# One change in three places: bias table written from 8 partitions, bias columns loaded once, TensorE's feed-forward steps in a loop

## The chip, the cores and the metric

The kernel runs on one core of a Trainium2 chip. The metric is the device time of one execution in microseconds (us); lower is better. In one core, TensorE (PE) multiplies matrices, ScalarE (ACT), VectorE (DVE) and GpSimd (POOL) do elementwise work, and SyncE (SP) issues the transfers here. Transfers run on 16 DMA engines. The on-chip memory (SBUF) has 128 partitions.

## What is computed

One hybrid decoder layer on 256 tokens of width 2048, in float32. Every weight matrix is read once from DRAM, so some 322 MB are read for one execution. The part of the reference that the change touches:

```
tbl = rel_bias.T                       # 8 heads x 32 buckets
s   = q @ k.T * scale + tbl[:, t5_bucket(rel)]     # rel = query position - key position
...
h2 = rmsnorm(x, g_pre_ffn)
u  = causal_dwconv(h2 @ w_up, conv_w, conv_b)      # 2048 -> 2 x 5632
u_gate, u_val = split(u, 2)
f  = (gelu(u_gate) * u_val) @ w_down               # 5632 -> 2048
x  = x + rmsnorm(f, g_post_ffn)
```

The bias of one head depends on `rel` alone. A row of 384 numbers per head therefore holds it all, and row p of the head's 128 x 256 table is that row shifted by p.

## The kernel before

**Weights.** A weight matrix comes in quads of four chunks, each chunk 512 KB into `wraw[:, c]` (c = 0 to 3). ACT rounds a chunk to `whi` (L484), DVE writes the remainder to `wlo` (L699), and TensorE multiplies both: the products high x high, high x low and low x high (L1101 to L1103 in `chunk_t`, L1127 to L1129 in `chunk_w`) add up in PSUM. There are 592 chunks. SP loads chunk c of the next quad when `lo_done` says that DVE is done with the one before it (L259, L269). ACT writes `whi[:, c]` again when `pe_done` says that TensorE has used it (L483). So the three engines and the queue go round in a ring, in an order fixed in the code of each engine.

**The start.** SP issues the input x, the first quad of columns (`mq`, quad 0), the input mem, small rows, the bias columns (L306), a one-hot matrix (L308), and quads 1 and 2. TensorE multiplies `rel_bias` (33 rows with the masked row) by the one-hot matrix (L1224); with the bias columns repeated 16 times, the result has 128 rows, row 8b + h being the row of head h. DVE copies it to `arena` (L764). SP waits for that (`s_rbc`, L316), writes the rows to a DRAM scratch (L317, 1024 rows of 1536 bytes: each of the 128 partitions 8 times), then issues quad 3 (L319), waits for the scratch (`s_scr`, L320), reads the scratch back shifted (L321, 1024 rows of 1024 bytes) as the tables that attention adds, and goes on to the loop of the memory keys (`mk`, L323). ACT takes chunks 0 and 1 of quad 3, the gates (L532), chunks 2 and 3, and then `tiles_hi` of mem (L511); DVE follows it in the same order, with one eviction (L712) between chunks 2 and 3, and then `tiles_lo` of mem (L742). TensorE runs chunk 0 of quad 3, two transposes of mem that need the first tiles of `tiles_lo` (L1192, by the wait at L1189), and the rest of quad 3. GpSimd waits for `s_scr` too (L414).

**The feed-forward part.** `w_up` and `w_down` are taken in 11 steps. A step has four quads of `w_up` (16 chunks, 384 matmuls of 256 columns) and two of `w_down` (8 chunks, 96 matmuls of 512 columns). TensorE does the `w_up` part of step s + 1 ahead of the `w_down` part of step s. ACT, DVE and SP run these steps in hardware loops (L669, L1054, L386), TensorE's code has ten steps written out one behind the other (L1433). Its other stages are partly loops of two or four trips with two quads in each (L1174, L1245, L1370, L1404).

Of the kernel before, what the change touches and what calls it, by code (L numbers as in the profile page):

```python
# [19 lines left out]
F32 = mybir.dt.float32  # L20
# [5 lines left out]
P = 128  # L26
S = 256
# [5 lines left out]
EPS = 1e-6  # L33
HEADS, GROUPS, DH = 8, 2, 128
HPG = HEADS // GROUPS
COPIES = 128 // HEADS
CB, CS = 32, 16
NC = (S - CB) // CS + 1
NC0 = (P - CB) // CS + 1
# [3 lines left out]
BUCKETS, MAXD = 32, 128  # L43
MASKED = -1e30
REL = 384
STEPS = FF // 512
# [17 lines left out]
Q0, G0 = {}, {}  # L64
# [15 lines left out]
A_MERGED, A_GATE = 0, 8192  # L80
# [7 lines left out]
W_RB = 1408  # L88
# [38 lines left out]
def build(nc, x, mem, w_in, cmp_pe_k, cmp_w1_k, cmp_w2_k, cmp_pe_v, cmp_w1_v, cmp_w2_v, rel_bias,  # L127
# [3 lines left out]
    with ctx:  # L131
# [12 lines left out]
        arena = sb("arena", [P, 12288])  # L144
        tables = sb("tables", [P, 2048])
        work = sb("work", [P, 2560])
# [16 lines left out]
        ps = [ctx.enter_context(nc.psum_tensor(f"bank{i}", [P, 512], F32)) for i in range(8)]  # L163
# [13 lines left out]
        s_pe2, s_oh, s_tab, s_tab2 = sem("w2_in"), sem("onehot_in"), sem("bias_tables_in"), sem("retention_tables_in")  # L177
        s_gpost = sem("post_gain_in")

        s_half, s_neg, s_pad = sem("half_const"), sem("masked_row"), sem("pads_zero")  # L180
# [5 lines left out]
        s_vt, s_ve, s_rbc, s_scr = sem("vectors_transposed"), sem("vectors_out"), sem("bias_row_out"), sem("bias_stored")  # L186
# [66 lines left out]
        def _(sp):  # L253
# [45 lines left out]
            for k in range(3):  # L299
# [3 lines left out]
            sp.dma_start(work[0:CB, 5 * P:6 * P], cmp_pe_k[0]).then_inc(s_rows2, 16)  # L303
            sp.dma_start(work[0:CB, 6 * P:7 * P], cmp_pe_v[0]).then_inc(s_rows2, 16)
            sp.dma_start(stack[:, :], c_stack[:, :]).then_inc(s_oh, 16)
            sp.dma_start(work[0:BUCKETS, W_RB:W_RB + P].rearrange("r (b h) -> r b h", b=COPIES),  # L306
                         rel_bias[:, :].unsqueeze(1).to_broadcast([BUCKETS, COPIES, HEADS])).then_inc(s_oh, 16)
            sp.dma_start(work[0:BUCKETS + 1, 1024:1024 + REL], c_onehot[:, :]).then_inc(s_oh, 16)  # L308
            sp.dma_start(wgr[:, :, :], rows(w_in, 0, C_NG, 24, KT)).then_inc(s_wg, 16)
            sp.dma_start(w2[:, 0], cmp_w2_k[0].rearrange("(k p) n -> p k n", p=P)).then_inc(s_pe2, 16)  # L310
# [3 lines left out]

            quad(2, lambda c: rows(w_in, 4 * c, C_MQ + 2 * GW))
            sp.wait_ge(s_rbc, 1)  # L316
            sp.dma_start(bass.AP(scratch.tensor, 0, [[REL, P], [P * REL, P // COPIES], [1, REL]]),  # L317
                         arena[:, A_GATE:A_GATE + REL].unsqueeze(1).to_broadcast([P, P // COPIES, REL])).then_inc(s_scr, 16)
            quad(3, lambda c: rows(w_in, 4 * c, C_MQ + 3 * GW))  # L319
            sp.wait_ge(s_scr, 16)  # L320
            sp.dma_start(tables[:, :].rearrange("p (h n) -> p h n", h=HEADS),  # L321
                         bass.AP(scratch.tensor, P - 1, [[HEADS * REL - 1, P], [REL, HEADS], [1, S]])).then_inc(s_tab, 16)
            loop(Q0["mk"], 2, 2, cols(w_mem_kv[:, :, :], 0))  # L323
            loop(Q0["mv"], 2, 2, wide_cols(w_mem_kv[:, :, :], MH * MD), into_wide)
            loop(Q0["nq"], 2, 2, cols(w_in, C_NQ))
# [69 lines left out]
        @block.gpsimd  # L395
        def _(pool):
            nc.gpsimd.memset(half, -0.5).then_inc(s_half, 1)
            pool.wait_ge(s_half, 1)
            nc.gpsimd.memset(work[BUCKETS:BUCKETS + 1, W_RB:W_RB + P], MASKED).then_inc(s_neg, 1)
            pool.wait_ge(s_neg, 1)  # L400

            for n, pad in enumerate((r_hi[:, 8 * S:], r_lo[:, 8 * S:], wg[:, 48 * KT:])):
                nc.gpsimd.memset(pad.bitcast(F32), 0.0).then_inc(s_pad, 1)
                pool.wait_ge(s_pad, n + 1)

            def rstd(n):

                pool.wait_ge(s_var, n + 1)
                nc.gpsimd.tensor_tensor(st[:, 4:6], st[:, 2:4], half.to_broadcast([P, 2]), ALU.pow).then_inc(s_rstd, 1)

            rstd(0)
            rstd(1)

            pool.wait_ge(s_scr, 16)  # L414
            for b in range(2):
                pool.wait_ge(evac[b], G0["mk"] // 2)
            nc.gpsimd.tensor_copy(work[:, W_MS:W_MS + 512], arena[:, A_MQ:A_MQ + 512]).then_inc(m_qst, 1)
            for b in range(2):
                pool.wait_ge(evac[b], G0["nq"] // 2)

            def values(m):
                pool.wait_ge(m_qst, m + 1)

                pool.wait_ge(m_o, m + 1)
                nc.gpsimd.tensor_copy(work[:, W_MVS:W_MVS + 512], arena[:, bass.ds(512 * m + A_MV, 512)]).then_inc(m_vst, 1)

            with pool.Fori(0, MH - 1) as m:
                values(m)

                pool.wait_ge(m_s, m + 1)  # L430
                pool.wait_ge(m_vst, m + 1)
                nc.gpsimd.tensor_copy(work[:, W_MS:W_MS + 512], arena[:, bass.ds(512 * m + (A_MQ + 512), 512)]).then_inc(m_qst, 1)
            values(MH - 1)

            pool.wait_ge(s_bkl, 2)
            with pool.Fori(0, HEADS) as h:

                pool.wait_ge(a_s, h + 1)
                nc.gpsimd.tensor_copy(work[:, W_QS:W_QS + S], arena[:, bass.ds(S * h + A_NQ, S)]).then_inc(a_st, 1)

            pool.wait_ge(s_tab2, 16)
            pool.wait_ge(a_o, HEADS)
            pool.wait_ge(s_swap, 32)

            def qk(src):
                return src.rearrange("p (a n) -> p a n", a=2)

            def rotate(r):
                qr, turned = work[:, W_QR:W_QR + 512], work[:, W_RT:W_RT + 512]
                nc.gpsimd.tensor_tensor(qk(qr), qk(arena[:, A_RQ:A_RQ + 2048])[:, :, bass.ds(S * r, S)], qk(tables[:, 0:512]),  # L450
                                        ALU.mult).then_inc(r_c, 1)
                nc.gpsimd.tensor_tensor(qk(turned), qk(arena[:, A_RSW:A_RSW + 2048])[:, :, bass.ds(S * r, S)], qk(tables[:, 512:1024]),
                                        ALU.mult).then_inc(r_c, 1)

                pool.wait_ge(r_c, 2 * r + 2)
                nc.gpsimd.tensor_tensor(qr, qr, turned, ALU.add).then_inc(r_q, 1)

            def head_rstd(r):
                pool.wait_ge(r_v, r + 1)
                nc.gpsimd.tensor_tensor(st[:, 44:46], st[:, 42:44], half.to_broadcast([P, 2]), ALU.pow).then_inc(r_rs, 1)  # L460

            rotate(0)
            with pool.Fori(0, RH - 1) as r:
                pool.wait_ge(r_q, r + 1)
                pool.wait_ge(r_i, r + 1)
                rotate(r + 1)
                head_rstd(r)
            head_rstd(RH - 1)
            rstd(2)
            rstd(3)  # L470

            pool.wait_ge(s_trl, 3 * KT // 2)
            nc.gpsimd.memset(arena[:, A_M:A_M + 4096], 0.0).then_inc(s_f0, 1)
            rstd(4)
# [212 lines left out]
        def _(dve):  # L687
            V = nc.vector
# [72 lines left out]
            V.tensor_copy(conv[:, :, :].rearrange("p a n -> p (a n)"), ps[2][:, 0:352])  # L761
            V.tensor_copy(peT[:, :, :].rearrange("p a n -> p (a n)"), ps[3][:, 0:64]).then_inc(s_ve, 1)
            dve.wait_ge(s_vt, 3)
            V.tensor_copy(arena[:, A_GATE:A_GATE + REL], ps[4][:, 0:REL]).then_inc(s_rbc, 1)  # L764
            dve.wait_ge(s_gp, 1)
            V.tensor_copy(work[0:48, W_SIG:W_SIG + S], ps[7][0:48, 0:S]).then_inc(s_gc, 1)

# [10 lines left out]
            for i in range(2):  # L778
                q = Q0["mv"] + 2 * i
# [8 lines left out]
            with dve.Fori(0, 2) as i:  # L788
                ch.enter(i, 2)
                for j in range(2):  # L790
                    m, q = 2 * i + j, 2 * i + (Q0["nq"] + j)
# [34 lines left out]
            for m, (kind, n) in enumerate(MIX):  # L826
                q, b = Q0["mix"] + m, (G0["mix"] + n) % 2
# [25 lines left out]
            for g, (ph, base) in enumerate((("rqk", A_RQ), ("rv", A_RV))):  # L853
                with dve.Fori(0, 2) as i:
                    ch.enter(i, NSA_LINKS * 2)
                    for j in range(2):
                        h, q = 2 * i + (HPG * g + j), 2 * i + (Q0[ph] + j)
# [35 lines left out]
            for i in range(2):  # L893
                q = Q0["rg"] + 2 * i
# [15 lines left out]
            with dve.Fori(0, 2) as i:  # L910
                ch.enter(i, RET_LINKS * 2)
                for j in range(2):
                    r, q = 2 * i + j, 2 * i + (Q0["bg0"] + j)
# [30 lines left out]
            for n in range(3):  # L944
# [7 lines left out]
                with dve.Fori(0, 2) as i:  # L952
                    ch.enter(i, (0, 8, 4)[n])
                    for j in range(2):
                        for b in range(2):
                            q, k = 2 * i + (Q0[f"br{n}"] + j), 4 * i + (2 * j + b)
# [27 lines left out]
            for i in range(4):  # L984
                q = Q0["wo"] + 2 * i
# [68 lines left out]
            with dve.Fori(0, (STEPS - 1) // 2) as i:  # L1054
                ch.enter(i, 16)
                for u in range(2):
                    q = 12 * i + (Q0["ffn"] + 6 * u)
# [32 lines left out]
        def _(pe):  # L1090
            T = nc.tensor
# [124 lines left out]
            for k in range(KT):  # L1216
# [4 lines left out]

            pe.wait_ge(s_oh, 48)
            pe.wait_ge(s_neg, 1)
            T.matmul(ps[4][:, 0:REL], work[0:BUCKETS + 1, W_RB:W_RB + P],  # L1224
                     work[0:BUCKETS + 1, 1024:1024 + REL], start=True, stop=True).then_inc(s_vt, 1)

            def gates_to_tokens():
# [74 lines left out]
            for m, (kind, n) in enumerate(MIX):  # L1302
                q, g = Q0["mix"] + m, G0["mix"] + n
# [109 lines left out]

            def up_quads(q, s):
                for n in range(4):
                    if s == 0 and n == 0:
                        transpose_tiles(M, 2, range(4))
                        quad(chunk_t, q, 0, up_group(s), H, {0: lambda: transpose_tiles(M, 2, (4, 5)),
                                                            1: lambda: transpose_tiles(M, 2, (6, 7))}, tiles_ready=(s_trl, KT))
                        continue  # L1420
                    quad(chunk_t, q + n, n % 2, up_group(s) + n // 2, H)

            def down(q, s, u):


                pe.wait_ge(s_al, s + 1)
                for n in range(4):
                    pe.wait_ge(s_dn, 8 * s + (2 * n + 2))
                    for k in range(2):
                        chunk_w(q + n // 2, 2 * (n % 2) + k, 2 + 2 * (n % 2), *YR, 4 * u + 2 * k, k == 0, k == 1)  # L1430

            up_quads(Q0["up0"], 0)
            for s in range(STEPS - 1):  # L1433
                q = Q0["ffn"] + 6 * s
                up_quads(q, s + 1)
                down(q + 4, s, s % 2)
            down(Q0["dn"], STEPS - 1, 0)


# [51 lines left out]
```

## Time and profile before

| | |
|---|---|
| median of 3 runs | 1792.09 us (1791.97 to 1792.09) |
| the profiled execution | 1792.09 us, of which the span from first to last instruction is 1790.1 us |
| TensorE busy | 1743.8 us, 97% of the span |
| VectorE, ScalarE, GpSimd busy | 1057.0, 786.9, 40.9 us |
| DMA | 327.88 MB, mean 183 GB/s |
| mean granted TensorE clock | 0.993 |

A matmul's busy time overlaps that of the next one, and so a busy TensorE is one that always has a matmul in flight. The time is TensorE's work plus what it spends with nothing to do. Times in the views are microseconds from the start of the span. "SPq" stands for SP's issuing of a transfer, which is not the transfer itself.

### The profile page before, as it was taken

The page shows a single profiled execution, that of the slowest core. Times are in us where ns is not written, and L with a number is a line of the kernel's source. Part 1 is how long each engine was busy: PE and PEld are TensorE (multiplying, and loading weights), DVE is VectorE, ACT ScalarE, POOL GpSimd, SP SyncE. Part 2 cuts the span into 40 slices and gives each one's busy share as a digit, 9 for nine tenths or more (in the row PEclk, how much of TensorE's full clock was granted, in tenths as well). Part 3 has the DMA queues.
Part 4 walks back from the last instruction along what each step waited for, and adds up shares of the span by engine and source line. Part 5 has one row for each costly group of instructions (what it writes and reads, how often), then busy time and mean ns, then how long its engine had stood idle before and what let it go on. Part 6 is the DMA issues. An engine that isn't in the chain of part 4 may idle for free.

```text
span 1790.1 us, 32746 instructions
## 1 busy us (share of the span) xinstructions
PE 1743.8 (97%) x12681; PEld 1659.8 (93%) x12681; DVE 1057.0 (59%) x1321; ACT 786.9 (44%) x1004; POOL 40.9 (2%) x47
## 2 busy tenths in 40 slices
PE   7999999999999999999999799999999999999997
PEld 6998999999899999999998599999999999999995
DVE  5644566666475444454465666666666666666666
ACT  5533345444333334334444445444444444444443
POOL 0000000000030000000000000000000000000000
PEclk9999999999999999999999899999999999999998
DMA  8755459435655566565566545556555656655653
GB/s 254 226 180 178 134 165 286 150 121 149 207 158 164 183 182 183 193 197 179 171 220 211 173 152 179 189 188 188 189 182 184 188 187 187 188 183 185 188 185 119
DMA packets 283016, 327.88 MB, mean 183 GB/s; under 512 B 12727, under 2 KB 241192, under 8 KB 282408
## 3 DMA queue, kind: packets, MB, share of 16 engines
q1 hardware_dynamic: 282920, 326.47, 58.1%
q8 instruction: 76, 1.25, 0.3%
q14 instruction: 20, 0.16, 0.0%
HBM read 321.71 MB, written 3.67 MB: 182 GB/s over the span
## 4 chain that ended last, share of the span: by engine, by line
PE 95%; DVE 2%; DMA 1%; issue 1%; ACT 1%; SPq 0%; POOL 0%; DVEq 0%; ACTq 0%; POOLq 0%
PE bank L1101 21%; PE bank L1103 21%; PE bank L1102 21%; PE bank L1127 8%; PE bank L1128 8%; PE bank L1129 8%; PE bank L1114 1%; PE bank L1116 1%; PE bank L1115 1%; DMA wraw<-in_w_in 1%; DVE arena L1004 0%; PE bank L1192 0%; ACT whi L484 0%; PE bank L1255 0%; PE bank L1357 0%
## 5 line engine op out<-in xcount | busy, mean ns | idle before, releaser
L699 DVE TENSOR_TENSOR wlo<-wraw,whi 128x1024 fp32r<-128x1024 f32 x592 | 728.4, 1235 | 597.0 <-ACT whi L484 596.0
L484 ACT ACTIVATE whi<-wraw 128x1024 fp32r<-128x1024 f32 x592 | 625.6, 1060 | 887.6 <-PE bank L1103 621.8
L1101 PE MATMUL bank<-h_hi,whi 128*128 128x256 f32 x2688 | 765.5, 285 | 0.5 <-DVE h_lo L742 0.3
L1103 PE MATMUL bank<-h_hi,wlo 128*128 128x256 f32 x2688 | 761.1, 283 | 0.0
L1102 PE MATMUL bank<-h_lo,whi 128*128 128x256 f32 x2688 | 761.0, 283 | 0.0
L1101 PEld LDWEIGHTS bank<-h_hi,whi 128*128 128x128 f32 x2688 | 516.4, 192 | 2.5 <-issue 1.1
L1102 PEld LDWEIGHTS bank<-h_lo,whi 128*128 128x128 f32 x2688 | 516.5, 192 | 0.6
L1103 PEld LDWEIGHTS bank<-h_hi,wlo 128*128 128x128 f32 x2688 | 516.3, 192 | 0.0
L1127 PE MATMUL bank<-whi,r_hi 128*128 128x512 f32 x352 | 137.1, 389 | 0.0
L1128 PE MATMUL bank<-wlo,r_hi 128*128 128x512 f32 x352 | 137.1, 389 | 0.0
L1129 PE MATMUL bank<-whi,r_lo 128*128 128x512 f32 x352 | 136.9, 389 | 0.0
L1101 PE MATMUL bank<-m_hi,whi 128*128 128x256 f32 x384 | 108.7, 283 | 0.0
L1102 PE MATMUL bank<-m_lo,whi 128*128 128x256 f32 x384 | 108.7, 283 | 0.0
L1103 PE MATMUL bank<-m_hi,wlo 128*128 128x256 f32 x384 | 108.7, 283 | 0.0
L1024 DVE SCALAR_TENSOR_TENSOR work<-bank,conv,work 128x254 f32<-128x254 f32 (+1 forms) x176 | 76.5, 476 | 5.8
L1129 PEld LDWEIGHTS bank<-whi,r_lo 128*128 128x128 f32 x352 | 66.1, 188 | 13.8
L1127 PEld LDWEIGHTS bank<-whi,r_hi 128*128 128x128 f32 x352 | 66.1, 188 | 13.5
L1128 PEld LDWEIGHTS bank<-wlo,r_hi 128*128 128x128 f32 x352 | 66.1, 188 | 13.3
L1127 PE MATMUL bank<-whi,m_hi 128*128 128x512 f32 x192 | 74.8, 390 | 2.0 <-issue 2.0
L1128 PE MATMUL bank<-wlo,m_hi 128*128 128x512 f32 x192 | 74.7, 389 | 0.0
L1129 PE MATMUL bank<-whi,m_lo 128*128 128x512 f32 x192 | 74.7, 389 | 0.0
L1101 PEld LDWEIGHTS bank<-m_hi,whi 128*128 128x128 f32 x384 | 73.7, 192 | 0.0
(210 smaller groups left out, 1596.2 us busy)
## 6 DMA issues: line engine op xcount, KB each, us to landing
wraw<-in_w_in SPq DMA_DIRECT2D x200, 512.0 KB, 3.5
wraw<-in_w_up SPq DMA_DIRECT2D x176, 512.0 KB, 4.5
wraw<-in_w_down SPq DMA_DIRECT2D x88, 512.0 KB, 3.6
wraw<-in_w_mem_kv SPq DMA_DIRECT2D x32, 512.0 KB, 4.5
wraw<-in_w_o SPq DMA_DIRECT2D x32, 512.0 KB, 4.4
wraw<-in_w_br_mem SPq DMA_DIRECT2D x16, 512.0 KB, 3.4
wraw<-in_w_br_nsa SPq DMA_DIRECT2D x16, 512.0 KB, 3.4
wraw<-in_w_br_ret SPq DMA_DIRECT2D x16, 512.0 KB, 3.4
```

What stands on the lines that cost most here:

```text
L484: nc.scalar.activation(whi[:, c], wraw[:, c], ACT.Copy).then_inc(hi_done, 1)
L699: V.tensor_tensor(wlo[:, c], wraw[:, c], whi[:, c].bitcast(F32), ALU.subtract).then_inc(lo_done, 1)
L1024: e = V.scalar_tensor_tensor(y, bank(j, t)[:, 0:S - d], conv[:, tap, bass.ds(4 * s + (44 * j + 2 * a + t), 1)], y, ALU.mult, ALU.add)
L1101: T.matmul(o, wh, xh, start=first and k == 0 and t == 0, stop=False, skip_group_check=True)
L1102: T.matmul(o, wh, xl, start=False, stop=False, skip_group_check=True)
L1103: e = T.matmul(o, wl, xh, start=False, stop=last and k == CK - 1, skip_group_check=True)
L1114: T.matmul(o, xh, wh, start=first and k == 0 and t == 0, stop=False, skip_group_check=True)
L1115: T.matmul(o, xh, wl, start=False, stop=False, skip_group_check=True)
L1116: e = T.matmul(o, xl, wh, start=False, stop=last and k == CK - 1, skip_group_check=True)
L1127: T.matmul(o, xh, vh[:, k, :], start=first and k == 0, stop=False)
L1128: T.matmul(o, xh, vl[:, k, :], start=False, stop=False)
L1129: e = T.matmul(o, xl, vh[:, k, :], start=False, stop=last and k == 1)
```

## The change

The bias columns are loaded once, as 32 x 8 numbers. The one-hot product then has 8 rows, one per head. They are written to the scratch by a transfer that reads 8 partitions and repeats each 128 times. The scratch has the head as its outer dimension, and the reading back follows that layout. TensorE's ten written-out feed-forward steps become a hardware loop of five trips with two steps in each.

```
-            sp.dma_start(work[0:BUCKETS, W_RB:W_RB + P].rearrange("r (b h) -> r b h", b=COPIES),
-                         rel_bias[:, :].unsqueeze(1).to_broadcast([BUCKETS, COPIES, HEADS])).then_inc(s_oh, 16)
+            sp.dma_start(work[0:BUCKETS, W_RB:W_RB + HEADS], rel_bias[:, :]).then_inc(s_oh, 16)
...
             sp.wait_ge(s_rbc, 1)
-            sp.dma_start(bass.AP(scratch.tensor, 0, [[REL, P], [P * REL, P // COPIES], [1, REL]]),
-                         arena[:, A_GATE:A_GATE + REL].unsqueeze(1).to_broadcast([P, P // COPIES, REL])).then_inc(s_scr, 16)
+            sp.dma_start(scratch[:, :, :], arena[0:HEADS, A_GATE:A_GATE + REL].unsqueeze(1).to_broadcast([HEADS, P, REL])).then_inc(s_scr, 16)
             quad(3, lambda c: rows(w_in, 4 * c, C_MQ + 3 * GW))
             sp.wait_ge(s_scr, 16)
             sp.dma_start(tables[:, :].rearrange("p (h n) -> p h n", h=HEADS),
-                         bass.AP(scratch.tensor, P - 1, [[HEADS * REL - 1, P], [REL, HEADS], [1, S]])).then_inc(s_tab, 16)
+                         bass.AP(scratch.tensor, P - 1, [[REL - 1, P], [P * REL, HEADS], [1, S]])).then_inc(s_tab, 16)
...
-            nc.gpsimd.memset(work[BUCKETS:BUCKETS + 1, W_RB:W_RB + P], MASKED).then_inc(s_neg, 1)
+            nc.gpsimd.memset(work[BUCKETS:BUCKETS + 1, W_RB:W_RB + HEADS], MASKED).then_inc(s_neg, 1)
...
-            V.tensor_copy(arena[:, A_GATE:A_GATE + REL], ps[4][:, 0:REL]).then_inc(s_rbc, 1)
+            V.tensor_copy(arena[0:HEADS, A_GATE:A_GATE + REL], ps[4][0:HEADS, 0:REL]).then_inc(s_rbc, 1)
...
-            T.matmul(ps[4][:, 0:REL], work[0:BUCKETS + 1, W_RB:W_RB + P],
+            T.matmul(ps[4][0:HEADS, 0:REL], work[0:BUCKETS + 1, W_RB:W_RB + HEADS],
                      work[0:BUCKETS + 1, 1024:1024 + REL], start=True, stop=True).then_inc(s_vt, 1)
...
-                    if s == 0 and n == 0:
+                    if isinstance(s, int) and n == 0:
...
             up_quads(Q0["up0"], 0)
-            for s in range(STEPS - 1):
-                q = Q0["ffn"] + 6 * s
-                up_quads(q, s + 1)
-                down(q + 4, s, s % 2)
+            with pe.Fori(0, (STEPS - 1) // 2) as i:
+                for u in range(2):
+                    q = 12 * i + (Q0["ffn"] + 6 * u)
+                    up_quads(q, 2 * i + (u + 1))
+                    down(q + 4, 2 * i + u, u)
             down(Q0["dn"], STEPS - 1, 0)
...
-    scratch = nc.dram_tensor("bias_rows", (P, HEADS, REL), F32).ap()
+    scratch = nc.dram_tensor("bias_rows", (HEADS, P, REL), F32).ap()
```

## Rows read from the trace of the kernel before

**Rows 1.** The page, busy time of the span's whole length.

```profile
PE 1743.8 (97%) x12681; PEld 1659.8 (93%) x12681; DVE 1057.0 (59%) x1321; ACT 786.9 (44%) x1004; POOL 40.9 (2%) x47
```

**Rows 2.** Windows: busy time by engine, granted clock, DMA share, GB/s.

```profile
20.00:30.00 10.00, 10.00 (x87) 10.00 (x87) 7.35 (x13) 5.14 (x10) 0.00 (x0) 1.00 1.17 266
30.00:40.00 10.00, 10.00 (x85) 10.00 (x84) 6.61 (x7) 4.65 (x5) 0.00 (x0) 1.00 0.74 227
1028.60:1777.00 748.40, 748.23 (x5295) 706.93 (x5295) 473.31 (x572) 346.25 (x405) 3.52 (x1) 1.00 0.57 180
```

**Rows 3.** Timeline of SP's transfer issues, 49 to 76 us.

```profile
49.25 0.37 SPq L317 DMA_DIRECT2D bias_rows<-arena  x1
49.67 4.46 SPq L260 DMA_DIRECT2D wraw<-in_w_in  x4
55.85 0.37 SPq L321 DMA_DIRECT2D tables<-bias_rows  x1
59.93 15.02 SPq L270 DMA_DIRECT2D wraw<-in_w_mem_kv  x6
```

**Rows 4.** Timeline of ACT, 49 to 71 us; in brackets the idle time before.

```profile
57.44 1.06 ACT L484 ACTIVATE whi<-wraw 128x1024 fp32r<-128x1024 f32 x1 [8.84 <-DMA wraw<-in_w_in]
58.96 1.06 ACT L484 ACTIVATE whi<-wraw 128x1024 fp32r<-128x1024 f32 x1 [0.46 <-DMA wraw<-in_w_in]
...
61.82 1.06 ACT L484 ACTIVATE whi<-wraw 128x1024 fp32r<-128x1024 f32 x1 [1.71 <-DMA wraw<-in_w_in]
63.30 1.06 ACT L484 ACTIVATE whi<-wraw 128x1024 fp32r<-128x1024 f32 x1 [0.41 <-DMA wraw<-in_w_in]
```

**Rows 5.** Chain that ended last, 46 to 78 us: start, length, what.

```profile
51.63 10.17 DMA wraw<-in_w_in
61.82 1.07 ACT whi L484
62.92 1.23 DVE wlo L699
64.14 0.60 DVE arena L712
64.75 1.13 DVE wlo L699
65.88 1.58 DVE m_lo L742 x4
67.50 0.66 PE bank L1192 x4
```

**Rows 6.** Transfers by line: count, KB of one, median us from issue to landing.

```profile
bias_rows<-arena SPq DMA_DIRECT2D x1, 1536.0 KB, 6.6
...
arena<-arena SPq DMA_DIRECT2D x2, 512.0 KB, 6.5
...
w<-in_cmp_w_v SPq DMA_DIRECT2D x1, 128.0 KB, 2.7
```

**Rows 7.** Windows of 1 us while the scratch is written, and while halves swap (L339).

```profile
51.00:52.00 1.00, 1.00 (x10) 0.87 (x9) 1.00 (x3) 0.00 (x0) 0.00 (x0) 1.00 1.04 358
52.00:53.00 1.00, 1.00 (x10) 0.96 (x9) 1.00 (x3) 0.00 (x0) 0.00 (x0) 1.00 1.03 353
...
426.00:427.00 1.00, 1.00 (x11) 1.00 (x10) 0.00 (x0) 1.00 (x6) 0.00 (x0) 1.00 1.15 246
427.00:428.00 1.00, 1.00 (x10) 1.00 (x10) 0.00 (x0) 1.00 (x7) 0.00 (x0) 1.00 1.00 254
```

**Rows 8.** Windows around TensorE's long idle time ahead of the feed-forward part.

```profile
1016.00:1020.00 4.00, 0.00 (x0) 0.00 (x0) 3.81 (x4) 2.38 (x5) 0.00 (x1) 0.51 0.02 5
1020.00:1025.00 5.00, 0.08 (x1) 0.09 (x2) 4.08 (x7) 2.20 (x4) 0.69 (x1) 0.50 0.34 91
1025.00:1030.00 5.00, 4.82 (x22) 4.45 (x23) 4.25 (x10) 3.35 (x8) 0.00 (x0) 0.53 0.54 223
1030.00:1035.00 5.00, 5.00 (x45) 5.00 (x44) 1.71 (x5) 1.57 (x4) 0.00 (x0) 1.00 0.01 3
```

**Rows 9.** TensorE's instruction queue from 1028 to 1777 us: packets, MB, share.

```profile
q8 instruction: 42, 0.69, 0.4%
```

**Rows 10.** The same queue from 784 to 876 us, inside loops of TensorE.

```profile
q8 instruction: 1, 0.02, 0.1%
```

**Rows 11.** Timeline of TensorE around a return of the `mk` loop.

```profile
99.43 0.28 PE L1102 MATMUL bank<-m_lo,whi 128*128 128x256 f32 x1
99.55 0.28 PE L1103 MATMUL bank<-m_hi,wlo 128*128 128x256 f32 x1
99.67 0.28 PE L1101 MATMUL bank<-m_hi,whi 128*128 128x256 f32 x1
99.79 0.28 PE L1102 MATMUL bank<-m_lo,whi 128*128 128x256 f32 x1
```

**Rows 12.** All instructions of L1101 that read mem: count, ns, first and last start.

```profile
L1101 PE MATMUL bank<-m_hi,whi x384: 283/283/283, 76.6 to 785.6; 128*128 128x256 f32 x192
```

More of the change, by code:

```diff
@@ L35 @@
 HPG = HEADS // GROUPS
-COPIES = 128 // HEADS
 CB, CS = 32, 16
```

## The prediction

> **What bounds the kernel now.** I read the page first, for the engine that is never free. TensorE has work in flight for 1743.8 us of 1790.1 [rows 1], and in the feed-forward part for 748.23 us of 748.40 [rows 2]. So the time is TensorE's work plus its few gaps: whatever makes TensorE idle is added to the time in full, and whatever only moves another engine or the queue costs nothing. The change touches two places, the bias write at about 50 us and the feed-forward part from 1028 us on. For each I looked for what stands between it and TensorE.
>
> At 50 us I read the chain that ended last. It runs through a load of weights: issued at 51.63, landed 10.17 us later, then ACT, DVE and the first tiles of mem, and TensorE starts its transposes at 67.50 [rows 5]. This load is chunk 2 of quad 3. SP issues it right behind the scratch write of 49.25 [rows 3], and ACT shows what that does: it stood idle for 8.84 us until chunk 0 was there at 57.44, then took chunk 1 at 58.96, chunk 2 at 61.82 and chunk 3 at 63.30 [rows 4]. The scratch write took 6.6 us to land [rows 6], that is until 55.85, which is also when SP got past its wait and issued the tables [rows 3]. The loads wait their turn behind the write, and the chain says that there is no slack left: a later chunk 2 is a later TensorE.
>
> **The write from 8 partitions.** Before, 1024 x 1536 bytes = 1.57 MB move at 353 to 358 GB/s [rows 7], so 4.4 to 4.6 us of transfer in a landing time of 6.6, and 2.0 us of start and end. The same bytes are written after, but they are read out of 8 partitions instead of 128. No row shows such a transfer, and so I bound it. Lower end: the number of source partitions does not matter, 4.6 us. Next: if each of the 8 partitions is served by one DMA engine, half of the 16 work, at 355 / 2 = 177 GB/s: 8.9 us. Upper end: the nearest row for few partitions is the swap of halves, two transfers that each read 64 partitions and write the other 64. With the DMA share at 1.00 to 1.15 they moved 246 and 254 GB/s, where 128 partitions gave 353 to 358 [rows 7]. The engines were as busy and moved less, so the partitions had become the limit. In proportion, 8 partitions of those 64 would give 250 / 8 = 31 GB/s and 1.57 MB would take 50 us. I take 30 us, the middle of 8.9 and 50: the swap is the only row that speaks of the partitions, and it speaks for a loss beyond halving the engines, but 64 to 8 is a long way for a straight line.
>
> The Trainium skill weighs this too. "SBUF — State Buffer", section "Door 1: The DMA port swizzle", says that a transfer's rate goes by how many of 16 ports its partitions reach, about 27 GB/s each, and that partitions 0 to 3 and 4 to 7 have one port each. By the page the write would run at some 54 GB/s, 29 us, and the sum below would be 27 us instead of 28 (an estimate from the page's figure). The trace agrees with its direction in the swap's 246 to 254 GB/s [rows 7].
>
> What the 30 us do: the write lands at 49.25 + 2.0 + 30 = 81 us instead of 55.85, 25.4 later. Chunks 0 to 3 of quad 3 queue behind it on the engines that it uses, and follow at 0.5 MB / 353 GB/s = 1.5 us each. Before, chunk 2 came 2.9 us behind chunk 1, not 1.5 [rows 4], as the tables had been issued by then [rows 3]; after, they are issued too late to push in. That gives back 1.4 us. Chunk 2 moves by 25.4 - 1.4 = 24.0 us, and by the chain TensorE with it. In that time TensorE has its transposes behind it and waits for chunk 0. Nothing behind SP's wait hurts further: the tables are wanted much later, by attention, and the `mk` loads were bound to DVE's releases of quad 3 (first at 59.93 [rows 3]), which move along; GpSimd waits for the write with its copy for the memory scores, also far off.
>
> **The clock.** After its long idle time TensorE's granted clock was 0.50 to 0.53, and in 5 us it did 22 matmuls where the next 5 us at clock 1.00 had 45 [rows 8]; that is the level of 1.2 GHz against 2.4. Such a spell costs about 2.4 us. Here the first of it falls on chunk 0 of quad 3, which is covered by the wait for mem's tiles. I take 2 us, between 0 and 2.4.
>
> **The loop.** The feed-forward part's instructions came in 42 packets of 16 KB (0.69 MB) for 11 steps [rows 9], 3.8 per step, so the loop's body of two steps is 7.6 packets or 125 KB. Loops of TensorE with two quads in the body were hardly fetched again: 1 packet in 92 us [rows 10], and a return costs nothing, since matmuls follow each other at 0.12 us right through it [rows 11]: the `mk` loop's matmuls start at 76.6 [rows 12], and its body of 192 of them at 0.12 us ends at 99.6. Whether a body five times as long stays inside is not shown. Lower end: nothing. Upper end: at each of the 4 returns TensorE waits for a fetch with no cover. The nearest rows are the landings of small transfers, 2.7 us for 128 KB alone and 6.6 in a full queue [rows 6]; the feed-forward part has a DMA share of 0.57 [rows 2], nearer to the first. That is 11 us, at the worst 26. I take 0.5 us per return, 2 us, as the matmuls that TensorE has already been given run on during the fetch; at the end of the body those are the long ones of 512 columns. The waits now compare with a register, one more small instruction per chunk; TensorE's `mk` loop does the same at an unchanged 0.12 us [rows 11].
>
> **What costs nothing.** The bias columns come as 32 short runs instead of 512. TensorE was busy for 10.00 of 10 us in both windows behind that load [rows 2], so the queue time saved there is hidden under its matmuls; if it were not, it could only gain. The one-hot matmul and its copy have the same 384 columns. The reading back moves the same 1024 runs of 1 KB. The memset writes one row.
>
> **The sum** against the profiled execution: 24.0 + 2 + 2 = 28 us on 1792.09 us, 1820. The median of the runs shown is the same 1792.09.
>
> **The rivals.**
>
> *Half the engines, nothing more.* The write takes 8.9 us, lands 4.3 later, gives back 1.4, and chunk 2 moves by 2.9; with up to 2 for the loop and up to 2 for the clock the time is 1795 to 1799, 1797 in the middle. For it: eight source partitions each held by one engine need not get in each other's way. Against it: in the swap, too, every engine worked and the rate fell. The page "DMA: Bandwidth & Descriptors", section on why a DMA increments its semaphore by 16, gives this as a rule, the engines being at most the largest number up to 16 that divides the outer dimension of both sides. Chance 0.17.
>
> *Not slower.* The write runs at its old rate whatever it reads from, since each row goes out to DRAM as before. Chunk 2 then even comes 1.4 us earlier or at the same time, and with a free loop the time is 1791 to 1794. It decides as long as the write's transfer stays under 4.6 + 1.4 + 3.6 = 9.6 us, 164 GB/s. For it: the bytes written are the same. Against it: the swap. Chance 0.12, of which 0.03 for a gain of over 0.2%, which would need a gap of TensorE that I don't see.
>
> *The loop stalls in full.* The body does not stay inside and every return costs 2.7 to 6.6 us: 11 to 26 us in place of 2, on top of the write: 1829 to 1844. For it: 125 KB against the small bodies of the other loops. Against it: the work already handed to TensorE. "Runtime: NRT & Kernel Launch", section "Instruction fetch mechanics", says that a taken branch whose target is outside the fetched window must fetch it first. Chance 0.11.
>
> *My forecast*, a write of 20 to 50 us: 0.60. Its own range is 1810 to 1840.
>
> **Chances and range.** A measurement of this kernel tells 0.2%, 3.6 us, from no change. Slower by more: 0.60 + 0.11 + half of the half-engines case (0.09) = 0.80. Within: its other half (0.08) and the 0.09 of the write at its old rate = 0.17. Faster: 0.03. The range for 8 in 10 reaches from near the lower end of the half-engines case to the upper end of the write and a little of the loop: 1796 to 1842.
>
> **What would show it.** ACT's idle time ahead of chunk 0 of quad 3 would be some 34 us instead of 8.84, the write's landing some 32 us instead of 6.6, and the DMA rate in between far below 353 GB/s. TensorE would idle for some 24 us ahead of its transposes, followed by a few us at clock 0.5. The feed-forward part would have gaps, if any, at the start of every second step, 137 us apart, at most 4 of them, and as many packets of instructions as before. If the write lands below 10 us, the prediction is wrong in its main term; if the gaps in the loop add up to 10 us, in its last.

## The result, and the profile after

The changed kernel takes 1834.09 us (median of 4 runs, 1830.67 to 1835.23) against 1792.03 us for the kernel before in the same comparison. The ratio is 1.0231, 95% interval 1.0218 to 1.0244: slower by 42 us where I forecast 28. The profiled execution has a span of 1833.7 us, 43.6 more than before.

The three waits of TensorE that are new or grew most, by what it waited for (engine, line; us in total, times, longest). The lines of the changed kernel have numbers three lower than before in TensorE's code.

```profile
PE bank L1189 <- ACT sig L529: 22.5, 1, 22.5
...
PE bank L1099 <- issue: 7.9, 4, 2.2
PE bank L1098 <- issue: 4.1, 5, 1.2
```

The first row is the wait behind the bias write: the last transposes of mem ahead of quad 3 wait for ACT's gates (L529), and ACT takes these behind chunks 0 and 1 of quad 3. The other two are in the feed-forward part, where before there were none (one of the five, 0.2 us, stands at its start and was there before). Both parts of the change cost something, in different places. First the write, in SP's issues and on ACT; these answer to [rows 3] and [rows 4].

```profile
49.16 0.81 SPq L315 DMA_DIRECT2D bias_rows<-arena  x1
50.02 28.49 SPq L259 DMA_DIRECT2D wraw<-in_w_in  x4
81.77 0.37 SPq L318 DMA_DIRECT2D tables<-bias_rows  x1
85.63 23.95 SPq L269 DMA_DIRECT2D wraw<-in_w_mem_kv  x10
```

```profile
83.14 1.06 ACT L481 ACTIVATE whi<-wraw 128x1024 fp32r<-128x1024 f32 x1 [34.57 <-DMA wraw<-in_w_in]
84.50 1.06 ACT L481 ACTIVATE whi<-wraw 128x1024 fp32r<-128x1024 f32 x1 [0.30 <-DMA wraw<-in_w_in]
...
85.98 1.06 ACT L481 ACTIVATE whi<-wraw 128x1024 fp32r<-128x1024 f32 x1 [0.32 <-DMA wraw<-in_w_in]
87.42 1.06 ACT L481 ACTIVATE whi<-wraw 128x1024 fp32r<-128x1024 f32 x1 [0.39 <-DMA wraw<-in_w_in]
```

SP passed its wait for the write 32.6 us after the issue (81.77 - 49.16), where it was 6.6 before. ACT idled 34.57 us instead of 8.84, and took chunk 2 of quad 3 at 85.98 instead of 61.82, that is 24.2 us later. The windows show the rate of the write, as [rows 7] did before, and the clock (columns as in [rows 2]).

```profile
51.00:52.00 1.00, 1.00 (x10) 0.87 (x8) 1.00 (x3) 0.00 (x0) 0.00 (x0) 1.00 0.46 52
52.00:53.00 1.00, 1.00 (x9) 0.96 (x9) 1.00 (x2) 0.00 (x0) 0.00 (x0) 1.00 0.45 51
...
70.00:80.00 10.00, 0.00 (x0) 0.00 (x0) 0.00 (x0) 0.00 (x0) 0.00 (x0) 0.50 0.58 78
...
85.60:90.00 4.40, 4.29 (x20) 4.29 (x21) 4.25 (x6) 3.69 (x8) 0.00 (x0) 0.51 0.99 319
90.00:95.00 5.00, 4.90 (x42) 4.66 (x41) 5.00 (x14) 5.00 (x13) 0.00 (x0) 1.00 0.97 309
```

The write ran at 51 to 52 GB/s instead of 353 to 358. The granted clock was at 0.50, the level of 1.2 GHz, while TensorE had nothing to do, and until 90 us. By then TensorE had done only four transposes and most of chunk 0 of quad 3 at that level. The chain that ended last shows that nothing was lost by it, since the next transposes had to wait for mem's tiles anyway. It answers to [rows 5]:

```profile
58.98 7.44 SPq L259
66.47 19.48 DMA wraw<-in_w_in
85.98 1.07 ACT whi L481
87.06 1.23 DVE wlo L696
88.29 0.60 DVE arena L709
88.89 1.13 DVE wlo L696
90.03 1.58 DVE m_lo L739 x4
91.65 0.66 PE bank L1189 x4
```

The transposes start at 91.65 instead of 67.50: 24.15 us later, the same as chunk 2. SP itself was held up as well. Its four issues of quad 3 took 28.49 us, and chunk 2 was issued only at 66.47.

In the feed-forward part a return of TensorE's loop looks like this (timeline of TensorE; in brackets the idle time before).

```profile
1377.82 0.39 PE L1126 MATMUL bank<-whi,r_lo 128*128 128x512 f32 x1
1378.90 0.38 PE L1098 MATMUL bank<-h_hi,whi 128*128 128x256 f32 x1 [0.70 <-issue]
1379.12 0.28 PE L1099 MATMUL bank<-h_lo,whi 128*128 128x256 f32 x1
...
1382.96 0.39 PE L1099 MATMUL bank<-h_lo,whi 128*128 128x256 f32 x1 [1.90 <-issue]
```

The first matmul of a trip is late, 16 matmuls run, and then there is a second gap of 1.90 us. "Issue" means that the profile shows nothing that TensorE waited for. Both gaps come at each of the 4 returns, 139 to 141 us apart. After two of them the clock fell as well. Here the second gap's end is followed by a spell at 0.50 with 14 matmuls in 2.5 us, where 2.8 us at clock 1.00 had 24 after another return:

```profile
1244.20:1247.00 2.80, 2.80 (x24) 2.80 (x25) 0.51 (x1) 1.06 (x1) 0.00 (x0) 1.00 0.09 31
...
1384.00:1386.50 2.50, 2.50 (x14) 2.50 (x14) 0.83 (x1) 1.06 (x1) 0.00 (x0) 0.50 0.06 16
```

TensorE's queue of instructions moved 86 packets in the whole execution (before it was 76, of which [rows 9] shows the 42 of the feed-forward part).

```profile
q8 instruction: 86, 1.41, 0.3%
```

### The profile page after: what moved, and what is told of

Read it like the earlier page. It is cut to its first block, busy times and chain, and to the rows that moved or that the text cites. A ratio compares the mean times of both kernels' runs of the same rounds, so it can differ in the third digit from the quotient of the medians.

```text
span 1833.7 us, 32977 instructions
## 1 busy us (share of the span) xinstructions
PE 1750.0 (95%) x12681; PEld 1663.7 (91%) x12681; DVE 1057.7 (58%) x1321; ACT 786.8 (43%) x1004; POOL 40.7 (2%) x47
## 4 chain that ended last, share of the span: by engine, by line
PE 93%; DVE 2%; DMA 2%; issue 1%; SPq 1%; ACT 1%; POOL 0%; DVEq 0%; ACTq 0%; POOLq 0%
PE bank L1098 21%; PE bank L1099 21%; PE bank L1100 21%; PE bank L1124 8%; PE bank L1125 8%; PE bank L1126 8%; DMA wraw<-in_w_in 1%; PE bank L1111 1%; PE bank L1112 1%; PE bank L1113 1%; SPq L259 1%; DVE arena L1001 0%; PE bank L1189 0%; ACT whi L481 0%; DVE wlo L696 0%
## 5 line engine op out<-in xcount | busy, mean ns | idle before, releaser
L1126 PEld LDWEIGHTS bank<-whi,r_lo 128*128 128x128 f32 x352 | 66.1, 188 | 13.9
```

The source lines that it names most:

```text
L1126: e = T.matmul(o, xl, vh[:, k, :], start=False, stop=last and k == 1)
```

## The experiments

Two theories were to be tested. The first: the write is slow because neighbouring partitions share a way out of SBUF; its rivals are the number of DMA engines and the number of partitions as such. The second: the loop's gaps are fetches of instructions that start at the branch; its rivals are a price of the branch or of the register arithmetic itself. Each kernel was timed in three rounds beside the kernel before (medians 1791.45, 1791.57 and 1791.93 us in the three sets). All diffs are against the kernel before unless something else is said.

### The two parts alone

`bias_only` is the changed kernel with TensorE's ten steps written out; `loop_only` is the kernel before with this alone:

```
-            for s in range(STEPS - 1):
-                q = Q0["ffn"] + 6 * s
+            with pe.Fori(0, (STEPS - 1) // 2) as i:
+                for u in range(2):
+                    q = 12 * i + (Q0["ffn"] + 6 * u)
...
```

> The kernel before with the bias part of the change alone (single load of the columns, 8 rows, write from 8 partitions, new scratch layout); TensorE's steps stay written out. Theory A, two separate costs that add up: the write lands 32.6 us after its issue as in the changed kernel, TensorE idles 22.8 us ahead of the mem transposes, the feed-forward part has no gap, and the time is 1792 + 24 to 26 = 1816 to 1818. The 1.5 us that the changed kernel lost in the compression stage (at about 326 us) may or may not come with it. Rival B, the bias part costs more or less alone because the two parts disturb each other: a time outside 1812 to 1822.

> The kernel before with TensorE's loop of five trips alone. Theory A (sum of separate costs): two gaps at each of 4 returns, 1.1 to 1.6 and 2.2 to 2.5 us, some clock spells behind them, together 16 to 18 us: 1808 to 1810, and some 10 more packets on TensorE's instruction queue (86 for 76). Rival B: without the write from 8 partitions the gaps are smaller or gone, under 1800.

Measured: bias_only 1816.49 us, ratio 1.0137 (1.0120 to 1.0154), 25.0 us over before. loop_only 1808.81 us, ratio 1.0094 (1.0077 to 1.0111), 17.4 us over. Together 42.4, and the whole change cost 42.1: the parts add up. In loop_only TensorE's waits from 1040 us on are the same two kinds as in the changed kernel:

```profile
PE bank L1102 <- issue: 7.1, 4, 1.9
PE bank L1101 <- issue: 3.5, 4, 1.2
```

and it had 86 packets of instructions, 52 of them in the feed-forward part, where [rows 9] had 42.

### Which partitions the write reads

These keep the 128 rows of the bias product and change the partitions that the write reads, so the same 1.57 MB go out into the same 1024 rows of the old scratch layout. The order in which the rows are written changes with the source.

```
-            sp.dma_start(bass.AP(scratch.tensor, 0, [[REL, P], [P * REL, P // COPIES], [1, REL]]),
-                         arena[:, A_GATE:A_GATE + REL].unsqueeze(1).to_broadcast([P, P // COPIES, REL]))...
spread8:
+            sp.dma_start(bass.AP(scratch.tensor, 0, [[REL, 8], [8 * REL, 128], [1, REL]]),
+                         arena[0:64:9, A_GATE:A_GATE + REL].unsqueeze(1).to_broadcast([8, 128, REL]))...
write16 (write64 likewise, with 64 and 16):
+            sp.dma_start(bass.AP(scratch.tensor, 0, [[REL, 16], [16 * REL, 64], [1, REL]]),
+                         arena[0:16, A_GATE:A_GATE + REL].unsqueeze(1).to_broadcast([16, 64, REL]))...
```

> The kernel before; only the scratch write differs: it reads 8 partitions, each 128 times, but partitions 0, 9, 18, ... 63 (they hold the rows of heads 0 to 7 as well) instead of neighbours. Theory A (partitions 0 to 3 and 4 to 7 share a way out of SBUF, and the 8 spread ones do not): the limit is the 8 engines, 177 GB/s or somewhat more, 7 to 9 us of transfer, landing in 9 to 11 us, and a time of 1792 + 1 to 4. Theory B (each partition is slow by itself, wherever it lies): landing in 32 us as in the changed kernel, 1815 to 1818.

> The kernel before; the scratch write reads partitions 0 to 15, each 64 times. Theory A (four neighbours share a way, some 27 GB/s as the changed kernel's 1.57 MB in 30.6 us over two groups gives): 4 groups, 15 us of transfer, landing in 17 us, chunk 2 of quad 3 later by 9 us: 1799 to 1803. Theory B (rate in proportion to partitions): the same number here, twice the changed kernel's rate. Theory C (the number of engines: 8 there, all 16 here): full rate, landing in 7 us, 1791 to 1793.

> The kernel before; the scratch write reads partitions 0 to 63, each 16 times. Theory A with groups that repeat every 32 partitions: 8 ways at 27 GB/s, 216 GB/s, 7.3 us of transfer, landing in 9.3: chunk 2 some 1 to 3 us later, 1792 to 1795. Theory B (rate in proportion to partitions): 64 of them could give 8 times the changed kernel's rate, 410 GB/s, no limit: landing in 6.6 us, 1791 to 1793. The landing tells them apart, the time hardly.

The windows from 51 to 52 us, in the order spread8, write16, write64 (last column GB/s):

```profile
51.00:52.00 1.00, 1.00 (x10) 0.97 (x10) 1.00 (x3) 0.00 (x0) 0.00 (x0) 1.00 0.52 197
```

```profile
51.00:52.00 1.00, 1.00 (x9) 0.96 (x10) 1.00 (x3) 0.00 (x0) 0.00 (x0) 1.00 0.89 101
```

```profile
51.00:52.00 1.00, 1.00 (x10) 0.87 (x8) 1.00 (x3) 0.00 (x0) 0.00 (x0) 1.00 0.95 217
```

| source partitions | GB/s | from SP's issue to past its wait, us | time, us | ratio (95%) |
|---|---|---|---|---|
| 0 to 7 (bias_only) | 51 | 32.6 | 1816.49 | 1.0137 (1.0120 to 1.0154) |
| 0, 9, 18, ... 63 (spread8) | 197 | 10.5 | 1793.50 | 1.0012 (1.0003 to 1.0022) |
| 0 to 15 (write16) | 101 | 16.8 | 1802.33 | 1.0057 (1.0040 to 1.0073) |
| 0 to 63 (write64) | 217 | 9.5 | 1795.70 | 1.0021 (1.0011 to 1.0030) |
| 0 to 127 (before) | 353 to 358 | 6.6 | 1791.57 | |

Eight partitions give 51 GB/s as neighbours and 197 nine apart. The DMA share was about half in both (0.46 and 0.52), which is 8 of 16 engines. So neither the number of partitions nor the number of engines sets the 51, but where the partitions lie. One difference is left between the two: bias_only writes the new scratch layout, where a head's 128 rows lie behind one another, and spread8 the old one. Write16 has neighbours with the old layout and moved 101 GB/s, which is 25 for four neighbours, where bias_only had 26. So the layout is an unlikely cause, but no run has 8 neighbours with the old layout. From 8 to 16 neighbours the rate doubles, and 64 give 217, not the eightfold of 51. Write16 rules out the engine count as well: the outer dimension of 16 goes with a DMA share of 0.89 at 101 GB/s, so the engines were held, not missing. Groups of four neighbours with some 26 GB/s each fit 8 and 16. The 64 partitions are 16 such groups but moved what 8 would (8 x 26 = 208, measured 217), so there two groups seem to share one way. The Trainium skill says so in "SBUF — State Buffer", section "Door 1: The DMA port swizzle": four neighbours share one of 16 ports, and the four 32 partitions further on share it too, with 27.2 GB/s for a port (an estimate from that figure: 54, 109 and 218 GB/s for 8, 16 and 64 partitions). The runs agree within 8%. With spread8 some of the 197 may be the first weight loads on free engines; 1.57 MB in the 8.5 us that are left of its 10.5 without the 2.0 of start and end would be 185. So half the engines is a fitting reading of it and not a proved one. Every time came as expected except write64's, 0.7 us over its interval's end. It is also 2.2 us over spread8's, although its write was done sooner. The loads of quad 3 landed 9.5 us after their issue (median) with spread8 and 11.5 with write64: the write from spread partitions leaves half the engines to them.

### The order on the queue

`moved` issues quad 3 ahead of the wait for the bias rows, with the write as before. `bias_moved` does the same to bias_only.

```
-            sp.wait_ge(s_rbc, 1)
-            sp.dma_start(bass.AP(scratch.tensor, ...
             quad(3, lambda c: rows(w_in, 4 * c, C_MQ + 3 * GW))
+            sp.wait_ge(s_rbc, 1)
+            sp.dma_start(bass.AP(scratch.tensor, ...
             sp.wait_ge(s_scr, 16)
```

> The kernel before with SP issuing quad 3 ahead of the wait for the bias rows and of the scratch write, which stays as it was (128 partitions). Theory A: the loads no longer queue behind the write and have landed when ACT wants them; TensorE's gaps of 0.7, 0.4 and 1.2 us between 62 and 68 us shrink to what the transposes need, so the time is 1 to 2 us shorter, 1789.5 to 1791. Rival: the mem tiles, made by ACT and DVE one behind the other, hold TensorE just as long: 1791 to 1792.

> bias_only (1816.5 us) with quad 3 issued ahead of the write. Theory A: quad 3 is there in time, TensorE goes on to about 75 us, and only the mk loads, which SP issues after its wait for the write (about 81 us), come late: chunk 0 lands at 86 to 89 us, behind the tables, and TensorE starts mk some 13 to 16 us late: 1804 to 1808. Rival B (a transfer from 8 neighbours disturbs the other loads or costs more than its queue place): over 1812.

Moved: 1791.16 us, ratio 0.9998 (0.9988 to 1.0008), no difference, so that the gain of 1 to 2 us did not come and the rival's time fits. In its trace TensorE's gaps at the mem transposes were gone, but they had been 0.3 us in all, where the expectation had put 2.3. It then waited 2.1 us instead of 1.7 in the compression stage at about 303 us, where loads set the pace. Bias_moved: 1809.19 us, ratio 1.0096 (1.0079 to 1.0113), 7.3 us better than bias_only and 1.2 over the expected interval. What TensorE now waited for is the first chunk of the `mk` loop, whose load SP issues behind its wait for the write:

```profile
PE bank L1098 <- DVE wlo L696: 15.5, 1, 15.5
```

Behind that wait the granted clock was at 0.51 until 95.4 us, with 22 matmuls in 4.7 us where the next 4.6 us at 1.00 had 40. This time TensorE itself was the next in line, and it fell back by another 2.1 us, which the expectation left out. So the slow write costs by what is queued behind it, as the chain said; with quad 3 out of the way, the next load took its place.

### The loop

`loop_slot0` puts the loop's first instruction at the start of a 16 KB block of instructions. `loop_hint` gives a prefetch hint for the closing branch at the head of each trip, and `loop_hint_slot0` has both. These are against loop_only:

```
-            with pe.Fori(0, (STEPS - 1) // 2) as i:
loop_slot0:
+            with nc.Fori(0, (STEPS - 1) // 2, engines=[pe.engine], head_slot={pe.engine: 0}) as i:
loop_hint:
+            with nc.Fori(0, (STEPS - 1) // 2, engines=[pe.engine], hint_back_edge=True) as i:
```

`loop_small` shortens the body, with the same matmuls in the same order; `loop_one_return` lengthens it:

```
loop_small:
-                    up_quads(q, 2 * i + (u + 1))
+                    with pe.Fori(0, 2) as a:
+                        for j in range(2):
+                            quad(chunk_t, 2 * a + (q + j), j, a + up_group(2 * i + (u + 1)), H)
loop_one_return:
-            with pe.Fori(0, (STEPS - 1) // 2) as i:
-                for u in range(2):
-                    q = 12 * i + (Q0["ffn"] + 6 * u)
+            with pe.Fori(0, 2) as i:
+                for u in range(4):
+                    q = 24 * i + (Q0["ffn"] + 6 * u)
...
+            for s in range(8, STEPS - 1):      # the last two steps written out
```

> As loop_only, with the loop's first instruction placed at the start of a 16 KB block of instructions instead of wherever the code ahead leaves it. Theory A (fetch by blocks): the first gap is the fetch of the block that holds the loop's head, the second comes 16 matmuls later because the head sits near the end of its block and the next block has not been fetched. With the head at a block's start the second gap goes and the first stays: one gap of 1 to 2 us per return, 1796 to 1800. Rival B (a return costs this much by itself, or the register arithmetic of the waits does): both gaps stay, 1808 to 1810. Rival C (both blocks are late whatever the head's place): a second gap of 2 us, 15 us behind the first, again 1808 to 1810.

> As loop_only, with the four w_up quads of a step written as an inner loop of two trips with two quads: the same matmuls in the same order, but the outer body holds 4.5 blocks of instructions of 16 KB instead of 7.6. There are then 14 returns and 10 loop entries more. Theory A (only a body that does not stay inside costs): no gaps, 1791 to 1794, and far fewer packets of instructions than 76. Rival B (a return or its register arithmetic costs 4 us by itself): 14 returns at 4 us, over 1840. Rival C (inner returns are free, outer ones cost since the body is fetched one block ahead only): as loop_only, 1808 to 1810.

> As loop_only (1808.8 us), with a prefetch hint for the loop's closing branch as the first instruction of each trip. Theory A (the gaps are fetches that start only at the branch): the block of the head is there when the branch is taken and the first gap, 1.0 to 1.6 us, goes; if the hint brings one block alone, the second gap, 16 matmuls later, stays at about 2 us: 1799 to 1804. If it brings both: 1792. Rival B (the gap at the branch is not a fetch): both stay, 1808.

> Both: the hint and the head at the start of a block (alone: 1797.1 us). Theory A: no gap left, 1791 to 1794. Rival B (the remaining gap is the branch's own cost or waits with registers): 1797 again.

> Eight of the ten steps as a loop of two trips of four steps, two written out behind it: 1 return instead of 4, the same register waits. Theory A (the cost goes by the return): at most the two gaps once, 1.3 to 4 us, with or without a clock spell of 1.7 us: 1793 to 1797. Rival B (the cost goes by the steps inside a loop): 0.8 of loop_only's 17.4 us, 1806.

| kernel | returns of the two-step or longer body | time, us | ratio (95%) | packets of instructions, whole execution |
|---|---|---|---|---|
| loop_only | 4 | 1808.81 | 1.0094 (1.0077 to 1.0111) | 86 |
| loop_slot0 | 4 | 1797.14 | 1.0031 (1.0020 to 1.0043) | 82 |
| loop_one_return | 1 | 1796.14 | 1.0025 (1.0013 to 1.0036) | 79 |
| loop_hint | 4 | 1793.48 | 1.0009 (1.0000 to 1.0019) | 83 |
| loop_hint_slot0 | 4 | 1793.21 | 1.0008 (0.9999 to 1.0018) | 46 |
| loop_small | 4, and 10 inner ones | 1792.77 | 1.0006 (0.9996 to 1.0016) | 43 |

In loop_slot0, TensorE's waits from 1040 us on are one row, the gap at the branch; the second kind is gone.

```profile
PE bank L1101 <- issue: 3.5, 4, 1.1
```

In loop_one_return both kinds came once:

```profile
PE bank L1102 <- issue: 1.9, 1, 1.9
PE bank L1101 <- issue: 0.7, 1, 0.7
```

In loop_hint and loop_small the same question had no row at all: no gap. Loop_small has 14 returns and all the register arithmetic, and its time is the same as before within the noise; matmul by matmul, TensorE kept exact step with the kernel before across all of them. So neither the branch nor the registers have a price here. What it lacks is the fetching:

```profile
q8 instruction: 43, 0.70, 0.2%
```

That is 33 packets fewer than the kernel before. In the feed-forward part it had 9, none of them between 1200 and 1750 us: its body is fetched once and stays. Loop_only's body is fetched in every trip. The fetches can be counted at the first return, from 1209 to 1223 us, in loop_only, loop_slot0 and loop_hint; the kernel before had 1 packet there.

```profile
q8 instruction: 3, 0.05, 1.2%
```

```profile
q8 instruction: 2, 0.03, 0.9%
```

```profile
q8 instruction: 2, 0.03, 0.9%
```

The aligned head and the hint each take one fetch away from the return. The hint leaves the matmuls, the branch and the registers as they are, and both gaps go. So the gaps are fetches that begin at the branch. The second gap depends on where the head lies. In my reading, which loop_slot0 bears out, the head's block in loop_only is used up after 16 matmuls, before the next block is there; with the head at a block's start the next block has the time of a whole block to arrive. For the hint I had allowed two outcomes, the first gap alone or both; it was both. How the hint does it is not shown. The hint with the aligned head needed 46 packets and the hint alone 83: with both, no packet came between 1200 and 1750 us, so the long body stayed inside as loop_small's did. Why it takes both for that stays open.

## Why the prediction was right or wrong, point by point

**What bounds the kernel** was right. Each idle time of TensorE came through in the total (25.0 + 17.4 against 42.1 us), and the 512 short runs that went away from the start gave back nothing that can be seen: SP issued the bias write at 49.16 us instead of 49.25, and at 48.4 to 49.2 in the other kernels that kept the runs.

**The write** was right in what it holds up and in size. I took 30 us of transfer and a landing in 32; it was 32.6 from the issue to SP's next step. That the size came out is in part luck: the 30 was the middle of two far ends, 8.9 and 50. The swap of halves pointed the right way, but its straight line gave 31 GB/s for 8 partitions and half the engines 177, where it was 51. The straight line is also wrong as a mechanism, since spread8 moved 197 GB/s with as few partitions: what counts is which ones. The Trainium skill's estimate, 54 GB/s and 29 us, was nearest, and it also gives the reason, which the swap's rows alone could not.

**Chunk 2 and the 1.4 us given back.** Forecast 24.0 us later, measured 24.2 at ACT and 24.15 at the transposes; chunk 2 now came 1.5 us behind chunk 1 instead of 2.9. Two parts were told wrongly without harm. I had the loads issued and waiting in the engines' queues, but SP could not even issue them (28.49 us for four). And TensorE did not have its transposes behind it: four of them stood waiting for the gates until 85.71 us.

**The clock** was mis-sized where I put it: 2 us at the write, and nothing was lost there, because the chain through DVE and not TensorE set the pace until 91.65 us. In bias_moved, where TensorE was next in line, it did cost 2.1 us. And it cost in a place I had not thought of, behind two of the loop's gaps, some 1.5 us each time.

**The loop is the term that failed.** I took 0.5 us per return, 2 us in all, "as the matmuls that TensorE has already been given run on during the fetch". Loop_only measured 17.4 us. Its trace has the same 12681 matmuls as the one before and can be laid beside it one by one: over the 4 returns TensorE fell back by 14.1 us, 3.6, 2.8, 2.8 and 5.0 (in the changed kernel, with a spell more, by 16.7). Of these 10.6 are the two rows of idle time (7.1 + 3.5), 1.6 a spell at half clock behind the last return, and 1.9 the restart behind the eight gaps. The trace's span is 16.7 us longer, and the other 2.6 lie elsewhere: 1.7 had come before the first return, most of it in the compression stage, and 0.9 came after the last matmul. Every kernel with the loop has that end, 13.5 to 13.9 us from the start of the last matmul to the end of the span instead of 12.9; its cause stays open. Two things were wrong in the prediction. The fetch is only partly covered, and it is followed by a second one, because one block of instructions is not the body. My rival of a loop that stalls in full, 11 to 26 us on top of the write and 1829 to 1844 us, is what happened, at 1834; I had given it 0.11. The end of 11 us, from landings of small transfers, was the better number; I left it for a cover for which I had no row. The Trainium skill spoke for that rival: by "Runtime: NRT & Kernel Launch", section "Instruction fetch mechanics", a taken branch out of the fetched window has to wait for a fetch. The trace agrees, with 3 packets at a return where the straight code had 1, and in loop_small, where no packet came between 1200 and 1750 us, there is no gap.

**The other signs.** The gaps came at every second step and 4 times, as said, but as pairs; the packets of instructions rose by 10, where I had said that they would stay. The gaps add up to 11.8 us (7.9 + 4.1, less the 0.2 that was there before), and so the sign that I had set for a wrong last term, 10 us, was met. A further 1.5 us of the changed kernel's 43.6 in the span arose in the compression stage. TensorE's waits there, 1.7 us before, were these:

```profile
PE bank L1314 <- DVE wlo L696: 2.1, 2, 1.5
PE bank L1111 <- DVE wlo L696: 1.1, 1, 1.1
```

Such waits differed by 1 or 2 us between several of the kernels, the write at rest or not; what moves them stays open.

The range of 1796 to 1842 thus held the time with the larger term of the forecast of 1820 right, and 15 of the 17 us of the smaller one missing. It held because it was wide for the write, not because it allowed for the loop, and that is luck.

## What to carry to other kernels

For a transfer that reads or writes few partitions, look first at which ones: here eight neighbours moved 51 GB/s, eight spread ones 197, and the same bytes out of all 128 some 355. Here it paid to compute the rows 16 times over, so that all 128 partitions held one. Then look at what is issued behind the transfer on the same queue, since that is where the price is paid. Before writing a loop on TensorE, count its instructions. Here a body of about 4.5 blocks of 16 KB stayed inside and was free at each of its 14 returns. A body of about 7.6 blocks did not, and cost 2.8 to 5.0 us per return, some 1.1 with its head aligned, and nothing with the branch hinted. In a profile this shows as "issue" waits at the loop's head and as a number of instruction packets that does not fall.

## What was not expected of the hardware

SP's issuing stood still with a slow transfer ahead: with the write at 51 GB/s, four issues of 512 KB took 28.49 us, where they took 4.46 before [rows 3]. The hint alone removed both gaps of a return. An aligned head removed one of them and 11.7 us of the 17.4 (1808.81 to 1797.14). None of the variants is measurably faster than the kernel before; the nearest, moved, is equal to it.
